# Hybrid decoder layer on eight cores: one value copy kept inside SBUF, an input load in two parts, one write-back exchanged, and the order of work changed in the first own tile

## The edit

- `load_x` takes a list of halves; in stage K the next tile's `x` is loaded half at 41 and half at 53.4, where both halves were at 44.
- `turn`: piece FF1+5 is written back in own tile 1 (it was 3), piece FF2+5 in own tile 3 (it was 1).
- Tile 5's values in the layout `Vd1` are copied from `vt` in SBUF, where they were read back from the scratch in HBM; the chunks 8 to 15 of `aT` become free only when that copy is done.
- In stage B of tile 4 the statistic of the memory's norm goes from 4 to 5, that of tile 5's norm from 13 to 15, and its norms follow at a pitch of 0.5 from 15.3.
- In `att_over` the second `back` of two, where it begins a new head pair, is put behind the next batch's `front`; the very last product `yT` is on VectorE.

```diff
--- before.py
+++ after.py
@@ -251,8 +251,8 @@
         T.op("dve", lambda: nc.vector.memset(U[:], 0.0), writes=[b_U])
         T.op("dve", lambda: nc.vector.memset(vmA[:], 1.0), writes=[b_vm])
 
-        def load_x(q, i, src):
-            for h in range(2):
+        def load_x(q, i, src, halves=(0, 1)):
+            for h in halves:
                 T.dma(q, x_sem[q][i][h], X[i][:, 4 * h:4 * h + 4, :], src[:, 4 * h:4 * h + 4, :],
                       writes=b_X[i][4 * h:4 * h + 4])
 
@@ -359,7 +359,7 @@
         done = {P_V, P_K, P_UM, P_Q}
         turn = dict(zip([P_FF1 + i for i in range(4)] + [P_FF2 + i for i in range(4)]
                         + [P_FF1 + 4 + i for i in range(4)] + [P_FF2 + 4 + i for i in range(4)],
-                        [0, 0, 0, 1, 2, 3, 1, 2, 0, 3, 1, 2, 3, 1, 2, 3]))
+                        [0, 0, 0, 1, 2, 3, 1, 2, 0, 1, 1, 2, 3, 3, 2, 3]))
         for j in range(NHALO, NT):
             seq += [(P_WOUT, j), (P_WOUT + 1, j)]
             if NHALO < j < NT - 1:
@@ -610,10 +610,10 @@
                 T.dma(vq, vsr_sem[vq][j % 2], Vd4[:, slot, :, :].rearrange("p r e -> p (r e)"),
                       vs[j % 2].rearrange("(c r) e -> c (r e)", r=4), reads=[b_vs[j % 2]], writes=[b_Vd4[slot]])
                 if j == NHALO + 1:
+                    T.dma(vq, vsr1_sem, Vd1[:, 0:4, :].rearrange("p b e -> p (b e)"), aT_hi[:, 0:3072], reads=b_vt,
+                          writes=b_Vd1[0:4])
                     for a_ in b_aT[8:16]:
-                        a_.r = a_.r + toks
-                    T.dma(vq, vsr1_sem, Vd1[:, 0:4, :], vs[j % 2].rearrange("(b p) e -> p b e", p=128),
-                          reads=[b_vs[j % 2]], writes=b_Vd1[0:4])
+                        a_.r = a_.r + toks + [(vsr1_sem.sem, vsr1_sem.val, "dma")]
 
             toks = []
             vq = "sp" if j <= NHALO + 1 else "pool"
@@ -808,7 +808,7 @@
                      reads=[bP_, b_E, b_E16], writes=[bP_])
             bt["P"] = (P_, bP_)
 
-        def back(bt):
+        def back(bt, e="pool"):
             P_, bP_ = bt["P"]
             n = len(bt["pv"])
             for hh in range(2):
@@ -837,7 +837,8 @@
                      reads=[b_ob[hh]], writes=[b_val[hh]])
             T.op("act", lambda: nc.scalar.activation(out=den[:], in_=den[:], func=AF.Exp, scale=-1.0),
                  reads=b_den, writes=b_den)
-            T.op("pool", lambda: nc.gpsimd.tensor_tensor(out=yT[:, ch, :], in0=val[:], in1=den[:], op=ALU.mult),
+            T.op(e, lambda: (nc.vector if e == "dve" else nc.gpsimd).tensor_tensor(out=yT[:, ch, :], in0=val[:], in1=den[:],
+                                                                                  op=ALU.mult),
                  reads=b_den + b_val, writes=[b_yT[ch]])
 
 
@@ -1084,18 +1085,27 @@
                         assert out >= need, (out, need)
                         h_()
 
+            kept = []
             for i in range(0, n + 2, 2):
                 for b in bts[i:i + 2]:
                     front(b)
                     out += 1
+                    while kept:
+                        back(kept.pop())
                 while used < spare and (used * n <= i * spare or used < 2):
                     used += 1
                     fill(1)
                 if i >= 2:
-                    for b in bts[i - 2:i]:
-                        back(b)
-                        if b["post"] is not None:
-                            fill(2)
+                    a, b = bts[i - 2:i]
+                    back(a)
+                    if a["post"] is not None:
+                        fill(2)
+                        if i < n and b["post"] is None:
+                            kept.append(b)
+                            continue
+                    back(b, "dve" if i == n else "pool")
+                    if b["post"] is not None:
+                        fill(2)
             fill(len(left))
 
 
@@ -1245,9 +1255,9 @@
         mln, mg = mem_groups()
         side = [(8, lambda: [T.wait("sp", (T.sem["pe"], T.cnt["pe"], "pe"))]
                  + [write_back(p_) for p_ in (P_V, P_K, P_UM, P_Q)])]
-        side += ln_side(mln, 0, 0.3, 4, 4.2, 0.3)
+        side += ln_side(mln, 0, 0.3, 5, 5.2, 0.3)
         if two:
-            side += ln_side(lns[j + 1], 7, 0.5, 13, 13.4, 0.6)
+            side += ln_side(lns[j + 1], 7, 0.5, 15, 15.3, 0.5)
         pst = pool_steps(j)
         side += [(5.5 + 0.6 * i_, f) for i_, f in enumerate(pst[:-1])] + [(16.5, pst[-1])]
         run(stage_B(j)[0] + mg, side)
@@ -1308,7 +1318,7 @@
                     a2 = stage_A(j + 2)
                     side += ln_side(a2, 10 if first else 6.2, 2, 33.5, 35.2, 1.2)
                     side += list(zip((24, 25, 26, 28), a2.splits(SQ)))
-                side += [(44, lambda j=j: load_x("pool", (j + 1) % 2, xr[j + 1 - NHALO]))]
+                side += [(at, lambda j=j, h=h: load_x("pool", (j + 1) % 2, xr[j + 1 - NHALO], (h,))) for h, at in ((0, 41), (1, 53.4))]
             if first or last:
                 side += [(1.5, ln2.stat)] + [(2.4 + 0.6 * k, lambda k=k: ln2.norm(k)) for k in range(8)]
             if last:
```

## The program it belongs to

```python
def reference(x, mem, g_mix, w_in, g_mem, w_mem_kv, w_pool, pool_scale, w_out,
              g_ffn, w_ff1, w_ff2, g_final):          # x (4, 8192, 1024), mem (4, 256, 1024)
    h = rmsnorm(x, g_mix)
    q, k, v, u, qm = split(h @ w_in)                  # 512, 512, 512, 256, 256 columns
    outs, lses = [], []
    for window, dilation in ((128, 1), (512, 4), (2048, 16)):
        o, l = dilated_window_attention(q, k, v, window, dilation, slopes)   # 8 heads of 64
        outs.append(o); lses.append(l)
    y_attn = sum(softmax(lses) * outs)                # merged by softmax denominators
    y_pool = pool_groups(u)                           # trailing mean over 2, 4, 8, 16 minus token, times w_pool
    km, vm = split(rmsnorm(mem, g_mem) @ w_mem_kv)
    y_mem = softmax(qm @ km.T / 8) @ vm               # 4 heads, 256 memory tokens
    x = x + concat(y_attn, y_pool, y_mem) @ w_out
    a = relu(rmsnorm(x, g_ffn) @ w_ff1)               # 4096 wide
    x = x + (a * a) @ w_ff2
    return rmsnorm(x, g_final)
```

## The kernel as it stood

| | us |
|---|---|
| time, median of 3 runs (1555.08 to 1558.02) | 1556.54 |
| the profiled execution's own time | 1556.25 |
| its span, core 0, the slowest | 1555.2 |
| spans of the cores | 1544.5 to 1555.2 |
| TensorE (PE) busy | 1502.4 (97%) |
| VectorE (DVE) busy | 922.5 (59%) |
| ScalarE (ACT) busy | 779.7 (50%) |
| GpSimd (POOL) busy | 141.7 (9%) |
| PE waited for DMA `ring<-wall`, whole span | 6.9, 2 times |
| PE waited for DVE `acc`, L439, whole span | 3.3, 2 times |
| PE waited for DVE `val`, L836, whole span | 1.4, 4 times |
| PE waited for DVE `val`, L439, whole span | 1.1, 1 time |
| PE waited for POOL `yT`, L840, whole span | 0.4, 1 time |
| POOL `yT<-val,den`, L840, 128x512 | 1.324 each, 48 of them |

### Its profile

How to read it: one execution, slowest core, us unless ns; L and a number is a source line. 1 busy time by engine, 2 the same in 40 slices (tenths; PEclk the granted TensorE clock), 3 DMA queues, 4 the chain that set the end, 5 groups by cost and what they waited for, 6 DMA issues and landing times.

```text
span 1555.2 us, 28119 instructions; the slowest of 8 cores (1544.5 to 1555.2 us)
## 1 busy us (share of the span) xinstructions
PE 1502.4 (97%) x9587; PEld 757.9 (49%) x9757; DVE 922.5 (59%) x1401; ACT 779.7 (50%) x1202; POOL 141.7 (9%) x195
## 2 busy tenths in 40 slices
PE   7989989999999999999999999999999999999997
PEld 3445535544554445554455445554455444554446
DVE  5686566664665647555566647656476555656534
ACT  6758664534544454543645345444545345454325
POOL 2011110101111110001000010001000000100000
PEclk9999999999999999999999999999999999999999
DMA  9899699758889567677556583346534373443542
GB/s 279 201 257 244 141 189 150 154 152 284 147 178 211 177 227 190 158 215 245 156 186 197 167 300 109 140 160 213 212 131 169 130 250 117 147 152 135 215 166 81
DMA packets 47339, 285.05 MB, mean 183 GB/s; under 512 B 6112, under 2 KB 11360, under 8 KB 15840
## 3 DMA queue, kind: packets, MB, share of 16 engines
q1 hardware_dynamic: 30576, 179.40, 33.8%
q0 software_dynamic: 15504, 103.62, 29.1%
q10 hardware_dynamic: 1120, 0.22, 0.1%
HBM read 283.55 MB, written 46.92 MB: 212 GB/s over the span
## 4 chain that ended last, share of the span: by engine, by line
PE 89%; DMA 5%; issue 3%; ACT 2%; DVE 1%; POOL 0%; ACTq 0%; DVEq 0%; SPq 0%; POOLq 0%
PE mm L408 74%; PE ob L825 7%; PE sc L800 4%; DMA ring<-wall 3%; PE sc L693 2%; DMA wscratch<-ring 1%; PE ob L693 1%; PE mm L693 1%; DMA X<-xh 1%; ACT sq L429 0%; ACT P L429 0%; DVE X L1021 0%; PE sc L408 0%; ACT KT L413 0%; ACT P L802 0%
## 5 line engine op out<-in xcount | busy, mean ns | idle before, releaser
L408 PE MATMUL mm<-aT,ring 128*128 128x512 bf16 (+2 forms) x2150 | 452.4, 361 | 15.1 <-DMA ring<-wall 6.9
L408 PE MATMUL mm<-h2T,ring 128*128 128x512 bf16 x1929 | 449.4, 379 | 7.1 <-issue 5.1
L802 ACT ACTIVATE P<-sc 128x1024 bf16<-128x1024 f32 x256 | 247.7, 1021 | 156.8 <-PE sc L800 155.8
L408 PEld LDWEIGHTS mm<-aT,ring 128*128 128x128 bf16 x2208 | 201.3, 98 | 211.3 <-issue 12.8
L408 PEld LDWEIGHTS mm<-h2T,ring 128*128 128x128 bf16 x1984 | 185.1, 98 | 214.1 <-issue 11.2
L807 DVE TENSOR_TENSOR P<-P,E 128x1024 bf16<-128x1024 bf16 x224 | 155.1, 696 | 186.1 <-ACT P L802 186.1
L967 ACT ACTIVATE rt<-mm 128x512 f32<-128x512 f32 x244 | 145.5, 597 | 227.6 <-PE mm L408 182.1
L977 DVE TENSOR_TENSOR aT<-rt 128x512 bf16<-128x512 f32 x240 | 172.6, 732 | 93.4 <-ACT rt L967 92.6
L429 ACT ACTIVATE sq<-X 128x512 f32<-128x512 f32 (+2 forms) x196 | 117.8, 609 | 136.6 <-DVE X L999 86.9
L408 PE MATMUL mm<-hT,ring 128*128 128x512 bf16 x721 | 161.5, 379 | 2.3 <-ACT KT L413 1.1
L825 PEld LDWEIGHTS ob<-P,Vd 128*128 128x128 bf16 x1664 | 112.4, 98 | 52.4 <-issue 4.7
(11 more groups left out here) (144 smaller groups left out, 1022.1 us busy)
## 6 DMA issues: line engine op xcount, KB each, us to landing
ring<-wscratch SPq DMA_DIRECT2D x125, 1024.0 KB, 5.3
ring<-wall POOLq DMA_DIRECT2D x43, 1024.0 KB, 11.0
wscratch<-ring SPq DMA_DIRECT2D x21, 1024.0 KB, 10.1
X<-xr POOLq DMA_DIRECT2D x16, 1024.0 KB, 12.3
out<-X POOLq DMA_DIRECT2D x14, 1024.0 KB, 9.5
X<-xh POOLq DMA_DIRECT2D x12, 1024.0 KB, 13.6
X<-xh SPq DMA_DIRECT2D x6, 1024.0 KB, 16.0
vscratch<-Vd POOLq DMA_DIRECT2D x24, 192.0 KB, 7.2
```

The lines of the kernel that those rows point to most:

```text
L408: T.op("pe", lambda: nc.tensor.matmul(out_ap, lhsT=l, rhs=r, start=(i == 0), stop=(i == n - 1)), reads=rd, writes=[b_out], mark=(i == n - 1))
L802: T.op("act", lambda: nc.scalar.activation(out=P_[:], in_=s_[:], func=AF.Exp, scale=0.125), reads=[bs_], writes=[bP_])
```

## Forecast, written ahead of the run

TensorE, busy for 97% of the span, was taken to bound the kernel. Terms of 3.4 + 0.5 + 0.4 + 2.5 + 1.6 = 8.4 us, less 0.9, gave 1549.0 us, range 1543.5 to 1554.5.

## Timing with the edit

The edit hardly moved the run time (-0.47%).

The changed kernel takes 1549.36 us (median) where the kernel before takes 1556.47 us: ratio 0.9953, 95% interval 0.9942 to 0.9963, 7.1 us less. In a second series it was 1547.81 against 1555.04 us, ratio 0.9954 (0.9941 to 0.9966). The time is that of the slowest core, and each core's span is known for each run; the mean of the eight spans moves less from run to run (standard deviation 0.4 to 0.7 us), so it is given beside the time where small terms are compared. In the second series that mean fell from 1548.68 to 1542.61 us.

A forecast was written before the change was run, and what follows sets the result against it.

The forecast's parts named there:

- The statistics: Tile 4's projections: later statistics put one and two whole matmul groups, 1.7 us each, in front of TensorE's waits; 3.4 us off.
- The waits of 1.08 and 2.44 us: Tile 4's projections: TensorE waits 1.08 us for the memory's sum of squares and 2.44 us for tile 5's.
- an earlier arrival carries through: Before the first FF2 piece: TensorE sets the start of the transfers, so the 4.3 us won earlier are kept.
- the chain of transfers: Before the first FF2 piece: load, write-back of 20.32 us, another load; TensorE waits 5.27 us, costing 7 us with slow matmuls.
- Attention of tile 4: Two waits before a new pair's value product, one of 0.62 us, shrink by 0.3 us each: 0.5 us off.
- the last product on VectorE: End of tile 4's attention: moving this product ends a 0.4 us wait for GpSimd.
- The copy inside SBUF: Tile 5's values, in the write-back's queue: long rows and one 768 KB HBM read spared win 2.5 of 7 us.
- The load of x in parts and the exchanged write-back: Tile 5: both move away from the last FF2 piece, which held TensorE up for 1.68 us; 1.6 us off.
- The strongest way to slower: Chunks 8 to 13 of aT wait for the copy; landing behind the ninth FF1 group costs some 8 us: 1560 us.
- 8.4 us of terms, less 0.9 us: Whole kernel: 3.4 + 0.5 + 0.4 + 2.5 + 1.6 = 8.4 us, less 0.9 for waits that grow elsewhere.

## Afterwards

### Why the prediction was right, point by point

The forecast was 1549.0 us (1543.5 to 1554.5) against 1556.54 us; the kernel takes 1549.36 us, ratio 0.9953. The main cause of the gain is that in the first own tile the norms' statistics come one and two matmul groups later, so that TensorE has work while VectorE finishes the sums of squares. With these two statistics put back in the changed kernel it took 1551.77 instead of 1547.81 us: 4.0 of the 7.2 us gained in that series (3.7 by the ratios 0.9978 and 0.9954). With them alone the kernel before became 3.0 us faster. The other terms are smaller; that all lie in tiles 4 and 5 is shown by the stretch from tile 6's output projection to the end, 1039.29 us before and 1039.43 after on core 0.

- **The statistics, forecast 3.4 us: right mechanism, too low on some cores.** The waits of 1.08 and 2.44 us went. I took it that nothing came in their place, but two waits for ScalarE's evacuations, 0.39 and 0.40 us, did: 2.7 us net, and 2.8 us is what the stretch shows where the clock stayed up (37.2 to 34.4 us). What I left out is the clock behind the 2.44 us wait: on core 0 of the kernel before the 24 matmuls behind it took 7.03 us, on core 1, after a wait of 2.47 us, 5.34. Core 0's stretch so fell by 4.46 us. The Trainium skill, "TensorE: Matmul & The Clock Gate", Part 1, says that the clock follows how busy the array has been, and that the number of matmuls which run at the lower clock at a kernel's start differs from run to run. The trace agrees in the middle of a kernel: with the statistics put back, the granted clock over 105 to 110 us was 0.66 on one core and 1.00 on another, in the same execution and with equal waits of about 2.5 us.
- **That an earlier arrival carries through the chain of transfers: right.** With the later statistics alone, the way from the statistic of tile 4's feed-forward part to its first FF2 group was 33.1 us in the mean of the cores, and 33.3 before; had the chain absorbed the gain it would have grown by 2.8 to 4.5. The load that begins it is issued when TensorE releases a buffer, 11.4 us before that statistic in every profile, so it moves with TensorE.
- **Attention of tile 4, forecast 0.5 us, and the last product on VectorE, 0.4 us: right.** Core 0's two stretches fell by 0.49 and 0.51 us. In the three kernels without these two edits (the later statistics alone, the copy alone, the load of x and the write-back alone) the way from the first scores to the output projection stayed at 52.7 to 53.6 us (whole change 52.5 to 52.9), and that from there to the statistic at 19.5 us on every core (whole change 19.0). Over all cores the first of these ways fell only from 52.8 to 52.5 or 52.6 us, since the later statistics lengthen it: with them alone it is 53.0 us. Against that the attention edit gives 0.5 us. The two edits were not run by themselves.
- **The copy inside SBUF, forecast 2.5 us: about right in the mean of the cores, too high on the slow ones, and it comes otherwise.** The copy alone brought 2.0 us (ratio 0.9988, 0.9978 to 0.9998), and without it the changed kernel's gain in mean core span was about 2 us smaller. I had taken it for a shortening of the same chain on every core. The chain is as I had read it: on 63 of the 64 cores profiled the load of the first FF2 piece is issued 0.6 us after the landing of the write-back of the buffer that it fills (1.5 us on one). But the copy helps in an uneven way. With the copy alone, the slower of tile 5's two value transfers, one for each layout, landed in 15 to 16 us on four cores, the write-back behind it took 11.7 to 13.4 us, and these cores don't wait for the piece at all. On the others it landed in 23 to 30 us, and the write-back took 17.6 to 22.6. On core 0 of the changed kernel the write-back took 22.5 us, more than the 20.32 of before; what became shorter were the loads ahead of it and behind it, 11.8 for 14.80 us and 10.78 for 11.28. The way to the first FF2 group fell by 1.35 us there. Of the 1.7 us by which the 8 matmuls behind the wait are too long, 0.5 us went (3.57 to 3.09 us), but the rest of the feed-forward part fell by 0.13 us only. That is 1.5 us in place of 2.5. The Trainium skill, "DMA: Bandwidth & Descriptors", section "Why small descriptors are slow (HBM only)", says that transfers from SBUF to SBUF do not pay the penalty of small descriptors. The runs don't settle whether that matters here: four cores had 15 to 16 us, where no core with the read had a slower transfer under 22, but on core 0 of the changed kernel the copy took 29.17 us. The rows also became longer at the same time (by the shapes in the diff 6144 for 1536 bytes; the page counts 46955 packets for 47339), so the two are not separated here.
- **The load of x in parts and the exchanged write-back, forecast 1.6 us: right where the wait was.** Core 0's tile 5 fell from 181.83 to 180.02 us, and with these two edits alone all cores had 180.0. In the time they brought 0.9 us (ratio 0.9991, 0.9981 to 1.0001, so not clear of nothing); three of eight cores of the kernel before had no such wait, and a fourth had 0.7 us of it. Which of the two did it was not separated.
- **The strongest way to slower, chunks of aT that wait for the copy, 8 us: the wait came, a loss from it is not seen.** VectorE stood for 4.1 us on core 0 and for 5.67 us on core 4, which became the slowest core. TensorE stood for 0.5 us on core 0, and on core 4 for 0.77, 0.55 and 0.49 us before the first FF2 group, as its timeline shows:

```profile
210.36 1.89 PE L408 MATMUL mm<-h2T,ring 128*128 128x512 bf16 x8 [0.77 <-ACT rt L968]
212.80 1.89 PE L408 MATMUL mm<-h2T,ring 128*128 128x512 bf16 x8 [0.55 <-ACT rt L968]
...
215.64 1.89 PE L408 MATMUL mm<-h2T,ring 128*128 128x512 bf16 x8 [0.49 <-ACT rt L968]
...
222.37 3.14 PE L408 MATMUL mm<-aT,ring 128*128 128x512 bf16 x8 [2.00 <-ACT sq L429]
```

But the first FF2 group starts when its piece is there. Core 4's piece was issued at 211.95, 0.6 us behind the landing of the write-back, and took 10.2 us to land. That is 222.1, and TensorE starts 0.25 us later, as it does on core 0 (221.85 and 222.10). So the 2.00 us are a wait for the piece, though the view names ScalarE. Had TensorE not stood before, it would have waited longer here. The way to the first FF2 group on core 4 stayed long, 34.87 us where it was 35.09 before, because the write-back took 22.6 us there (21.9 before).

- **8.4 us of terms, less 0.9 us: right by some luck.** Core 0's own stretches fell by 8.6 us, of which a start 1.4 us later in that execution, in a part that the change leaves alone, hid some. On that core the statistics gave 1.1 us more than forecast and the copy 1.0 us less, and the two misses cancel. The time fell by 7.1 us. The half clock left out and the ScalarE waits left out went opposite ways, and the transfer terms count in full only on the cores that waited.

### What to carry to other kernels

When an engine waits at a reduction in an otherwise full stretch, issue the reduction one or two groups later and let the work behind it run first; count with the wait also the matmuls that run at half clock behind it. Read the waits of all cores before pricing a transfer: the time goes by the slowest core, and a transfer that becomes quicker on half of the cores brings the time only what the others gain. When a copy's source is a buffer that is soon written again, look up when the copy lands, since the wait moves from its reader to the next writer; whether it costs time depends on what the bounding engine waits for next, here a weight piece that came later still. And before a named releaser is taken for the cause, look at the same wait on the other cores: here the fixed distance of 0.6 us from the write-back's landing to the load told more than the name.

### What the runs showed of the hardware that I had not expected

- Equal waits of TensorE, 2.44 to 2.48 us, were followed by half clock on some cores and by full clock on others of the same execution, which is worth 1.6 to 1.7 us in 24 matmuls.
- Value transfers issued at the same point of the program took very different times on the cores of one execution: in the second profile of the changed kernel the slower of the two landed in 13.6 to 15.3 us on four cores and in 25.1 to 29.9 us on the other four. In both profiles of the changed kernel exactly one core of each pair (0 and 1, 2 and 3, 4 and 5, 6 and 7) needed over 33 us to the first FF2 group, and the other 30.5 to 30.7 us. In one the late ones were the even cores, in the other 0, 2, 5 and 7. With the read put back in the changed kernel all eight needed 31.3 to 35.8 us. What decides which of the two it is, was not tried.
